# Hyena stage: the skip term moved from the filter spectrum to the gating, with a GpSimd multiply, and the order of spectral units changed

### What does this kernel compute?

```python
def fft_long_conv(z, kfull):
    L = z.shape[1]
    zf = jnp.fft.rfft(z, n=2 * L, axis=1)
    kf = jnp.fft.rfft(kfull, n=2 * L, axis=0)
    return jnp.fft.irfft(zf * kf[None], n=2 * L, axis=1)[:, :L]

def hyena_mixer(u, conv_w, conv_b, w1, b1, w2, b2, w3, freq, skip):
    L = u.shape[1]
    uc = short_conv3(u, conv_w, conv_b)
    v, x1, x2 = jnp.split(uc, HY_ORDER + 1, axis=-1)
    k = hyena_filters(L, w1, b1, w2, b2, w3, freq)
    z = v.astype(jnp.float32)
    for o, gate_o in enumerate((x1, x2)):
        z = gate_o.astype(jnp.float32) * (fft_long_conv(z, k[:, o]) + skip[o].astype(jnp.float32) * z)
    return z.astype(u.dtype)
```

### What was edited?

The tap-zero addition leaves `scale`. GpSimd multiplies z by the skip row in place, once per step, as soon as TensorE has read z for its transform; `gated` adds the product to each of its four blocks, one more VectorE operation for each. The filter units run in the order even, sum, diff instead of sum, diff, even. VectorE does all four z units ahead of the first `spectrum` half, where it did two z units ahead of each half. The reload of the skip rows waits for the GpSimd multiply instead of the scale.

```diff
--- before.py
+++ after.py
@@ -1329,7 +1329,7 @@
     g_h, g_dec, g_g, g_abs, g_acc, g_pm, g_sum, g_inv = (sem("g_" + x) for x in (
         "h", "dec", "g", "abs", "acc", "pm", "sum", "inv"))
     sp_t, sp_c, sp_d, z_d = (sem("fft_" + x) for x in ("t", "c", "d", "zd"))
-    i_t, z_new = sem("inv_t"), sem("z_new")
+    i_t, i_skip, z_new = sem("inv_t"), sem("inv_skip"), sem("z_new")
     UC, SP_ = ar(B_UC, T), ar(B_UC + T, T + 2)
     HALF = [ar(B_T1 + i * H, H) for i in range(2)]
     DEC = [ar(B_T1 + i * 256, 256) for i in range(2)]
@@ -1370,7 +1370,7 @@
     FWD.update({("odd", b, ty): 4 + 2 * b + ty for b in range(2) for ty in range(2)})
     INV = {("even", 0, 0): 8, ("even", 0, 1): 9, ("even", 1, 0): 2, ("even", 1, 1): 3}
     INV.update({("odd", b, ty): 10 + 2 * b + ty for b in range(2) for ty in range(2)})
-    K_UNITS = [(mb, kind) for mb in range(2) for kind in ("sum", "diff", "even")]
+    K_UNITS = [(mb, kind) for mb in range(2) for kind in ("even", "sum", "diff")]
     Z_UNITS = [(mb, kind) for mb in range(2) for kind in ("even", "odd")]
 
     class Hyena(Stage):
@@ -1389,7 +1389,7 @@
             def rows(c):
                 if c:
                     g.wait_ge(g_dec, 16 * c)
-                    g.wait_ge(g_inv, 2 * c)
+                    g.wait_ge(i_skip, 2 * c)
                 g.dma_start(SQ[:, 0:768], ins["hy_rows"][c]).then_inc(rows_in, 16)
 
             def add_abs(n):
@@ -1405,6 +1405,11 @@
             for n in range(6):
                 if n < 5:
                     w3(n + 1)
+                g.wait_ge(sp_t, 10 * n + 10)
+                g.wait_ge(rows_in, 16 * (n // 2 + 1))
+                z = role("v", n // 2)
+                nc.gpsimd.tensor_tensor(z, z, SKIP[n % 2].unsqueeze(1).broadcast_to([P, 8, 256]),
+                                        ALU.mult).then_inc(i_skip, 1)
                 if n % 2 and n < 5:
                     rows(n // 2 + 1)
                 if n < 5:
@@ -1676,12 +1681,7 @@
             def scale(n):
 
                 v.wait_ge(g_sum, n + 1)
-                v.wait_ge(rows_in, 16 * (n // 2 + 1))
                 link(ts(INVN, PS[:, 6, 0:256], 1e-6, float(T), ALU.add, ALU.mult))
-                at_zero, skip = PM[0:1, 0, 0, :], ACC[0:1, 0:256]
-                link(stt(skip, INVN[0:1, :], 1.0 / T, SKIP[n % 2][0:1, :], ALU.mult, ALU.mult))
-                v.wait_ge(g_pm, 8 * (n + 1))
-                tt(at_zero, at_zero, skip, ALU.add)
                 nc.vector.reciprocal(INVN, INVN).then_inc(g_inv, 1)
 
             def two(s):
@@ -1738,11 +1738,13 @@
 
                 c, o = n // 2, n % 2
                 z, x = role("v", c), role(("x1", "x2")[o], c)
+                v.wait_ge(i_skip, n + 1)
                 for b in range(4):
                     v.wait_ge(i_t, 4 * n + b + 1)
                     t, zb = ZT[b % 2], z[:, 2 * b:2 * b + 2, :]
                     link(tt(t, PS[:, 4 + b, :].rearrange("p (b c) -> p b c", b=2),
                             INVN.unsqueeze(1).broadcast_to([P, 2, 256]), ALU.mult))
+                    link(tt(t, t, zb, ALU.add))
                     tt(zb, t, x[:, 2 * b:2 * b + 2, :], ALU.mult).then_inc(z_new, 1)
 
             def back(c, i):
@@ -1771,13 +1773,13 @@
             conv(x1)
             for n in range(6):
                 at = tiles_at(n)
-                for mb in range(2):
-                    for u in (2 * mb, 2 * mb + 1):
-                        z_unit(n, u)
-                    v.wait_ge(sp_d, 10 * n + 8 + 2 * mb)
-                    if mb and n < 5:
-                        conv(at[0])
-                    spectrum(n, mb)
+                for u in range(4):
+                    z_unit(n, u)
+                v.wait_ge(sp_d, 10 * n + 10)
+                spectrum(n, 0)
+                if n < 5:
+                    conv(at[0])
+                spectrum(n, 1)
                 if n < 5:
                     conv(at[1])
                 gated(n)
```

### Where does the old version spend its time?

How to read it: one execution, slowest core, us unless ns; L and a number is a source line. 1 busy time by engine, 2 the same in 40 slices (tenths; PEclk the granted TensorE clock), 3 DMA queues, 4 the chain that set the end, 5 groups by cost and what they waited for, 6 DMA issues and landing times.

```text
span 4469.2 us, 50108 instructions
## 1 busy us (share of the span) xinstructions
PE 4143.1 (93%) x19469; PEld 3037.7 (68%) x19469; DVE 1887.0 (42%) x2155; ACT 1248.3 (28%) x1881; POOL 1425.5 (32%) x989
## 2 busy tenths in 40 slices
PE   7998998899999999648999999998999989999997
PEld 5776774346666664446888888886666668888886
DVE  4254661225665663672263314314444465323322
ACT  3222320211221220213142223224445544223222
POOL 1430000000000004772244444443444444444443
PEclk8999999999999999879999999999999999999998
DMA  6111004200000002531123232232000022233233
GB/s 225 38 38 52 1 0 180 97 20 20 24 20 19 21 15 76 95 73 56 57 91 97 94 104 94 98 104 76 24 20 24 25 90 94 94 99 99 94 99 103
DMA packets 108439, 307.30 MB, mean 69 GB/s; under 512 B 16884, under 2 KB 34575, under 8 KB 107968
## 3 DMA queue, kind: packets, MB, share of 16 engines
q1 hardware_dynamic: 94752, 264.14, 18.9%
q0 software_dynamic: 6064, 26.82, 1.6%
q10 hardware_dynamic: 7472, 14.22, 0.9%
HBM read 281.82 MB, written 20.97 MB: 68 GB/s over the span
## 4 chain that ended last, share of the span: by engine, by line
PE 62%; issue 17%; POOL 11%; DVE 6%; ACT 2%; DMA 2%; POOLq 0%; ACTq 0%; SPq 0%; DVEq 0%
PE banks L274 21%; PE banks L288 11%; PE banks L2801 6%; POOL w_parts L259 6%; PE banks L671 5%; PE banks L1454 4%; PE banks L957 3%; PE banks L1481 2%; PE banks L2875 2%; DVE neg_max L1036 2%; PE banks L2904 1%; PE banks L2891 1%; PE banks L1435 1%; DMA w_ring<-in_weights 1%; PE banks L1280 1%
## 5 line engine op out<-in xcount | busy, mean ns | idle before, releaser
L259 POOL TENSOR_TENSOR w_parts<-w_ring,w_parts 128x1024 fp32r<-128x1024 f32 x344 | 835.8, 2431 | 1126.7 <-ACT w_parts L252 1126.7
L274 PE MATMUL banks<-x_high,w_parts 128*128 128x512 f32 x2944 | 912.1, 390 | 0.0
L252 ACT ACTIVATE w_parts<-w_ring 128x1024 fp32r<-128x1024 f32 x344 | 364.5, 1060 | 1291.3 <-PE banks L274 1283.7
L274 PEld LDWEIGHTS banks<-x_high,w_parts 128*128 128x128 f32 x2944 | 552.6, 188 | 117.0 <-issue 2.1
L274 PE MATMUL banks<-x_low,w_parts 128*128 128x512 f32 x1472 | 572.7, 389 | 0.0
L288 PE MATMUL banks<-hidden,w_ring 128*128 128x512 f32 x1152 | 521.6, 604 | 34.7 <-DMA w_ring<-in_weights 18.7
L274 PE MATMUL banks<-hidden_high,w_parts 128*128 128x512 f32 x1600 | 482.1, 391 | 6.0 <-POOL w_parts L259 6.0
L288 PEld LDWEIGHTS banks<-hidden,w_ring 128*128 128x128 f32 x1152 | 216.1, 192 | 308.0 <-issue 287.1
L3009 DVE TENSOR_TENSOR_SCAN arena<-arena,flags 128x128 f32<-128x128 f32 (+3 forms) x192 | 229.8, 1201 | 285.7 <-ACT arena L2950 284.3
L274 PEld LDWEIGHTS banks<-hidden_high,w_parts 128*128 128x128 f32 x1600 | 301.9, 189 | 70.9 <-POOL w_parts L259 6.8
L274 PEld LDWEIGHTS banks<-x_low,w_parts 128*128 128x128 f32 x1472 | 276.3, 188 | 58.8 <-issue 1.9
(11 more groups left out here) (410 smaller groups left out, 6064.1 us busy)
## 6 DMA issues: line engine op xcount, KB each, us to landing
w_ring<-in_weights SPq DMA_DIRECT2D x460, 512.0 KB, 3.5
resid<-in_xT ACTq DMA_DIRECT2D x2, 2048.0 KB, 27.1
resid<-in_xT POOLq DMA_DIRECT2D x1, 4096.0 KB, 14.3
arena<-in_fn_seq POOLq DMA_DIRECT2D x1, 4096.0 KB, 19.3
resid_spill<-resid POOLq DMA_DIRECT2D x1, 4096.0 KB, 12.6
hidden<-resid_spill POOLq DMA_DIRECT2D x1, 4096.0 KB, 14.1
s_in<-hidden SPq DMA_DIRECT2D x4, 1024.0 KB, 7.8
hidden<-s_in SPq DMA_DIRECT2D x32, 128.0 KB, 5.1
```

The lines of the kernel that those rows point to most:

```text
L252: nc.scalar.activation(WP[:, g % 2, 0, :], WR[:, (g % RING) * TILE:(g % RING + 1) * TILE], ACT.Identity).then_inc(w_hi, 1)
L259: nc.gpsimd.tensor_tensor(WP[:, g % 2, 1, :], WR[:, (g % RING) * TILE:(g % RING + 1) * TILE], WP[:, g % 2, 0, :].bitcast(F32), ALU.subtrac ...
L274: mm = nc.tensor.matmul(PS[:, bank + h // H, :], w[a][:, k % KB, :], srcs[b][:, k, at + h:at + h + H], start=(first and i + q == 0), stop= ...
```

### What were the times without the change?

| | |
|---|---|
| median of 3 runs | 4471.01 us (4468.17 to 4473.21) |
| profiled execution | 4471.01 us, span 4469.2 us |
| TensorE (PE) busy | 4143.1 us, 93% |
| VectorE (DVE) busy | 1887.0 us, 42% |
| ScalarE (ACT) busy | 1248.3 us, 28% |
| GpSimd (POOL) busy | 1425.5 us, 32% |
| from 1080 to 1680 us, steps 0 to 5 of the Hyena stage | granted TensorE clock 1.00 |

### What did the forecast say?

TensorE was taken to set the pace, VectorE's first spectrum only just in time. Late spectra 30 us, step 5 plus 9, savings minus 3 gave 36 us, 35 with step 0's slack: 4506 us, range 4484 to 4515 us.

### Faster or slower?

Run time went up by 1.1%.

| | before | after |
|---|---|---|
| median | 4472.11 us (4 runs, 4468.17 to 4478.79) | 4520.69 us (4 runs, 4517.73 to 4527.79) |
| ratio, 95% interval | | 1.0109 [1.0097, 1.0122] |
| profiled execution, its span | 4471.01 us, 4469.2 us | 4516.43 us, 4514.6 us |
| PE, DVE, ACT, POOL busy | 4143.1, 1887.0, 1248.3, 1425.5 us | 4161.0, 1914.3, 1247.6, 1451.2 us |

The kernel is 48.6 us slower. VectorE and GpSimd do some 26 to 27 us more each, most of it added operations and, on VectorE, held ones; TensorE issues the same 19469 matmul instructions and yet is busy for 18 us more.

The account below looks back on a forecast made before the run.

Parts of the forecast that it names:

- The late order: First spectrum on VectorE, step 1: behind all four z units it ends near 1214.5, 3 us late for TensorE's inverse.
- The hold: First spectrum on VectorE: GpSimd's 5.1 us multiply holds it until 1202.8, so it ends at 1217.6, 6.1 us late.
- The size of the wait: TensorE before the first inverse: 6.1 us late in step 1, 30 us for five steps, slightly less in step 0.
- slack from a transpose: Step 0: a transpose adds slack before the first inverse, so the sum of 36 us becomes 35 us.
- a wait was priced by its length alone: TensorE's first inverse: each step counted as the spectrum's 6.1 us lateness, five steps as 30 us.
- Step 5: Both spectra on the chain: first starts 7.5 us later net, longer gating adds about 1.5 us; 9 us in the sum.
- What the change gives back: Twelve removed one-row scale operations, 0.41 us each, and the shorter last filter unit: 5 us at most, 3 us taken.
- 1.4 us of slack: Step 1 before the change: first spectrum and z units end on VectorE at 1210.1, TensorE wants the inverse at 1211.49.

### Why was the prediction right in direction, and too low?

The main cause: VectorE's first spectrum half, the product of filter and z that TensorE's first inverse transform needs, came 4.6 to 5.5 us too late for TensorE's first inverse in every step, because it was put behind all four z units and because GpSimd's new multiply held it, and TensorE's clock then fell in the wait. With the old order and a multiply that runs after both spectra the kernel took 4474.80 us, 1.0005 [0.9995, 1.0014] of the time before, against 4520.69 us with the change as it was made.

- *The late order.* The prediction said that a spectrum behind all z units ends 3 us after TensorE's projection tile. That held: with the multiply moved out of the way, the waits were 2.1 to 3.05 us.
- *The hold.* It said that an operation with both inputs in SBUF stands still until GpSimd's multiply is done, as another stage of the trace had shown (2.3 us in the mean instead of 0.69). That held: the operation took 3.17 us and ended 0.55 us after the multiply, while operations with one input in PSUM took their usual 0.69 us. This agrees with the Trainium skill, page "SBUF — State Buffer", section "SBUF: two separate sides", by which VectorE and GpSimd share a pair of ports, which whoever starts first keeps for the whole instruction, and by which a VectorE operation with two SBUF inputs needs the pair against a GpSimd operation that reads SBUF.
- *The size of the wait.* It said 6.1 us per step, 30 us for five steps; the trace shows 26.6 us. GpSimd's multiply took 4.51 us and not the 5.1 us scaled from a 512-element one, and in step 0 the wait was about 1 us shorter, for which the prediction had allowed 1 us of slack from a transpose.
- *The step that failed: a wait was priced by its length alone.* The sum had no term for the matmuls behind it. In the changed kernel the granted clock is 1.00 before the 5.5 us of idleness and 0.60 in the 4 us after it, so that the inverse takes 8.6 to 10.2 us instead of 7.07 us: 12.0 us in steps 0 to 4, a quarter of the loss. With throwaway matmuls in the wait the clock stayed at 1.00, the inverse took 7.17 us, and the kernel took 4510.51 us instead of 4520.69 us. The trace of before already showed it: the one inverse that had to wait, for 6.52 us in step 5, took 8.92 us where all others took 7.07. The Trainium skill, page "TensorE: Matmul & The Clock Gate", section "What's actually happening", has the same direction: the throttled clock of 1.2 GHz is the resting state, and activity releases the full 2.4 GHz; in step 0 of the changed kernel the first 3.85 us behind the wait ran at a granted 0.50, that is 1.2 GHz.
- *Step 5.* It said 9 us for the last step, where VectorE itself is the chain, with the longer gating at its end. The waits and inverses give 4.0 + 3.0 us and the last block 1.6 us, 8.6 us in all. The clock costs little here: the second inverse began 14.8 us after the first, when VectorE was ready, whether the first took 9.75 us, as the change was made, or 7.17 us, with the multiply moved behind both spectra.
- *What the change gives back.* It said 3 us, for the removed one-row operations of the scale and the shorter last filter unit. The wait for the scale fell by 0.8 us and those for z units by 1.2 us, while waits for the convolution rose by 1.2 us: 0.8 us. Against this, the filter's sums and units took 1.8 us more, for which there was no term.

Against the forecast of 35 us, which took 1 us off for step 0, the waits were 2.4 us shorter, step 5 0.4 us less, the savings 2.2 us smaller and the filter's sums and units 1.8 us longer. These nearly cancel; the 12.0 us of clock are what carried the time out of the range of 4484 to 4515 us.

In the stage itself the two parts nearly add up. With the old order of z units and spectra put back alone the kernel took 4501.39 us, with GpSimd's multiply moved behind both spectra alone 4504.85 us: gains of 19.3 and 15.8 us, against 45.9 us for both. TensorE's waits for the first spectrum in steps 0 to 4 were 12.5 us where the hold was left, 14.3 us where the late order was left, and 26.6 us with both; the slower inverses behind them 5.4, 6.8 and 12.0 us. The gains of the two whole kernels add up to 35.1 us, 10.8 us less than both together. The profiled executions show where such a difference can lie: outside the Hyena stage these two kernels took 4.8 and 4.0 us more than the kernel before, and the changed kernel 3.6 us less. In the stage alone, which was 49.0 us longer after the change, the gains are 23.3 and 19.3 us, against 44.5 us for both. What makes the rest of the program vary by these amounts stays open.

Also open is why the clock fell behind one wait and not behind another of the same length. A wait of 2.8 us for the filter's sums in step 5, which every one of these kernels has, left the clock at 1.00 in the 4.5 us behind it before the change and at 0.62 after the change; most of the 1.8 us of filter sums and units lies there.

### What carries over to other kernels?

Where only 1.4 us of slack keep an engine from waiting, count what a reordering puts ahead of the operation that releases it, and where a new GpSimd operation will land among VectorE's SBUF-only ones: here the same multiply stretched no spectrum operation when it ran after both spectra. Price a wait of TensorE as its length plus what the matmuls behind it lose at the lower clock, from an inverse or tile in the same trace that already had to wait. Where two parts of a change delay the same operation, undo each alone and both together, and compare the stage that they touch as well as the whole kernel: here the rest of the program differed by up to 4.8 us between executions.

### What did the hardware show unexpectedly?

The fall of the clock is not a fixed price of a wait: with the old order put back alone, a wait of 2.33 us was followed by an inverse of 8.76 us and one of 2.35 us by 7.14 us; with the multiply alone moved behind both spectra, 3.04 us by 10.05 us and 3.05 us by 7.17 us. And the hold between VectorE and GpSimd went both ways: with the old order, where GpSimd's multiply began 0.08 us behind a VectorE operation of 1.23 us with both inputs in SBUF, the multiply took 5.51 us instead of 4.51 us, and the next VectorE operation 5.42 us instead of 1.23 us.
